# The four heads of a matrix memory in another order on TensorE, with gate tiles and convolution steps moved

**Profile.** The page is one execution under the profiler, slowest core; times in us unless marked ns, Lnnn a source line. Parts: engine busy times, 40 slices in busy tenths (PEclk is TensorE's granted clock), DMA queues, the critical chain, the costliest instruction groups (busy, mean ns, idle before and its releaser), DMA issues.

```text
span 3623.9 us, 63941 instructions
## 1 busy us (share of the span) xinstructions
PE 3330.0 (92%) x21656; PEld 3013.3 (83%) x21656; DVE 2347.5 (65%) x4945; ACT 1828.0 (50%) x3251; POOL 67.3 (2%) x131
## 2 busy tenths in 40 slices
PE   7889998998969899887999988999989999979999
PEld 6679877998959879776999976888769999968887
DVE  3656665652689734565577788666654777796665
ACT  3454455332525525534555576555545555585544
POOL 0200020000000000000000000000000000000000
PEclk9899999998979999998999999999979999999999
DMA  5235533555515463333555521655425555505554
GB/s 181 70 117 183 183 119 117 177 183 195 175 41 169 140 218 123 126 122 105 177 183 181 184 87 64 203 193 194 169 66 170 183 181 182 171 0 180 192 194 152
DMA packets 149526, 548.16 MB, mean 151 GB/s; under 512 B 16666, under 2 KB 16714, under 8 KB 148880
## 3 DMA queue, kind: packets, MB, share of 16 engines
q1 hardware_dynamic: 143136, 521.21, 42.7%
q0 software_dynamic: 6256, 25.12, 1.9%
HBM read 543.06 MB, written 3.20 MB: 151 GB/s over the span
## 4 chain that ended last, share of the span: by engine, by line
PE 52%; issue 35%; DVE 10%; ACT 3%; POOL 0%; DMA 0%; DVEq 0%; ACTq 0%; POOLq 0%
PE bank L534 15%; PE bank L535 15%; PE bank L536 14%; DVE acc L2081 2%; DVE ring_low L466 1%; PE bank L1186 1%; PE bank L2023 1%; PE bank L2602 1%; DVE second_hot L3727 1%; PE bank L594 1%; DVE first_hot L3722 1%; PE bank L1334 1%; PE bank L1323 1%; PE bank L821 0%; ACT work_tok L612 0%
## 5 line engine op out<-in xcount | busy, mean ns | idle before, releaser
L466 DVE TENSOR_TENSOR ring_low<-ring,ring_high 128x1024 fp32r<-128x1024 f32 x943 | 1144.6, 1223 | 575.2 <-ACT ring_high L460 571.5
L534 PE MATMUL bank<-h_feat_low,ring_high 128*128 128x256 f32 x4032 | 1154.8, 286 | 29.6 <-DVE ring_low L466 18.6
L535 PE MATMUL bank<-h_feat_high,ring_low 128*128 128x256 f32 x4032 | 1148.5, 285 | 0.0
L536 PE MATMUL bank<-h_feat_high,ring_high 128*128 128x256 f32 x4032 | 1148.0, 285 | 0.0
L460 ACT ACTIVATE ring_high<-ring 128x1024 fp32r<-128x1024 f32 x943 | 980.7, 1051 | 111.7 <-PE bank L536 101.9
L534 PEld LDWEIGHTS bank<-h_feat_low,ring_high 128*128 128x128 f32 x4032 | 781.7, 194 | 38.0 <-DVE ring_low L466 21.0
L535 PEld LDWEIGHTS bank<-h_feat_high,ring_low 128*128 128x128 f32 x4032 | 781.7, 194 | 2.6
L536 PEld LDWEIGHTS bank<-h_feat_high,ring_high 128*128 128x128 f32 x4032 | 781.5, 194 | 0.0
L534 PE MATMUL bank<-ring_low,hid_high 128*128 128x512 f32 x1280 | 500.4, 391 | 5.3 <-DVE hid_low L3758 4.4
L535 PE MATMUL bank<-ring_high,hid_low 128*128 128x512 f32 x1280 | 499.9, 391 | 0.0
L536 PE MATMUL bank<-ring_high,hid_high 128*128 128x512 f32 x1280 | 499.4, 390 | 0.0
(11 more groups left out here) (541 smaller groups left out, 3769.7 us busy)
## 6 DMA issues: line engine op xcount, KB each, us to landing
ring<-stream SPq DMA_DIRECT2D x994, 512.0 KB, 3.3
row<-rows POOLq DMA_DIRECT2D x16, 512.0 KB, 5.1
bias_c<-bias_by_distance POOLq DMA_DIRECT2D x1, 3072.0 KB, 14.3
mem<-mem POOLq DMA_DIRECT2D x2, 1024.0 KB, 5.3
x_kept<-x_tok POOLq DMA_DIRECT2D x2, 1024.0 KB, 5.8
x_tok<-x_kept POOLq DMA_DIRECT2D x2, 1024.0 KB, 5.9
bias_a<-bias_by_distance POOLq DMA_DIRECT2D x1, 1536.0 KB, 9.0
x_tok<-x POOLq DMA_DIRECT2D x1, 1024.0 KB, 5.4
```

The source lines that it names most:

```text
L466: V.tensor_tensor(self.low[:, g % RING, :], self.ring[:, g % RING, :], self.high[:, g % HIGH, :].bitcast(F32), ALU.subtract).then_inc(self ...
L534: T.matmul(out, lh, rl, start=start, stop=False, **kw)
L535: T.matmul(out, ll, rh, start=False, stop=False, **kw)
L536: return T.matmul(out, lh, rh, start=False, stop=stop, **kw)
```

**Timings so far.**

- time, median of 3 runs: 3623.67 us (3616.12 to 3628.48)
- profiled execution: time, span: 3625.7 us, 3623.9 us
- granted TensorE clock, whole span: 0.961
- busy share of the span: PE, DVE, ACT: 92%, 65%, 50%
- heads, 1018 to 1070 us: PE busy, DVE busy, granted clock: 34.19 us, 39.77 us, 0.63
- output norm to gates, 1070 to 1089 us: PE busy, DVE busy, granted clock: 11.24 us, 17.56 us, 0.71
- conformer norm, 1207 to 1240 us: PE busy, DVE busy, granted clock: 25.01 us, 20.25 us, 0.79
- one rounding of a tile on ACT (L460), mean: 1051 ns
- one split of a tile on DVE (L466), mean: 1223 ns

**Reference program.**

```python
qk = silu(causal_dwconv(concat([aq, ak]), mlstm_conv_w, mlstm_conv_b))      # 4 taps
mq, mk = split(qk, 2)
# per head (one chunk of 256 tokens), mlstm_chunkwise:
dmat = where(causal, bcum[:, None] - bcum[None, :] + ic[None, :], -inf)
m_t  = max(bcum + m, max(dmat))
w    = exp(dmat - m_t[:, None])
sqk  = (q @ k.T) * w
den  = sum(sqk, -1)
h    = (sqk @ v) / max(abs(den), exp(-m_t))[:, None]
# all heads
hf   = (h - mean(h)) * rsqrt(var(h) + 1e-5)
y_a  = sigmoid(ao) * (hf * mlstm_norm) * silu(az)
u    = causal_dwconv(ba * sigmoid(bb), conf_dw_w, conf_dw_b)                 # 31 taps
y_b  = silu(layernorm(u)) * silu(bz)
merged = sigmoid(mg0) * (y_a @ w_branch0) + sigmoid(mg1) * (y_b @ w_branch1) + ...
```

**Patch.** In TensorE's order the scores of heads 0 and 1 come first, and then the scores of head h+2 stand between turn and values of head h. ScalarE's exponents and VectorE's decays move with them. Four tiles of the first gate's projection are issued ahead of the turn of the normed output, which gets the banks 4 to 7; their rounding and splitting stand before the norm's statistics. In VectorE's head loop 42 convolution steps are issued in place of 76, and 40 are issued in the query projection, where there were none. Tiles of the value projection are rounded and split four ahead, before the gate rows; four tiles of what follows the conformer are rounded and split inside its norm.

```diff
 Mlstm.__init__
-        self.t_y = Turn(c, KT, lambda j, k: self.hr[:, k, j * P:(j + 1) * P], "dve")
         self.g_ao = GateInto(c, ACT.Sigmoid, col(c, "bin_ao", 0, 8), y, ready)
+        self.t_y = Turn(c, KT, lambda j, k: self.hr[:, k, j * P:(j + 1) * P], "dve", banks=(4, 5, 6, 7))
 Mlstm.pe
-        for h in range(4):
+        def scores(h):
 ...
+        def turn(h):
 ...
+        def values(h):
 ...
+        scores(0)
+        scores(1)
+        for h in range(4):
+            turn(h)
+            if h + 2 < 4:
+                scores(h + 2)
+            values(h)
+        for j in range(4):
+            self.g_ao.proj.pe(T, j)
         self.t_y.pe(T, self.normed.end())
-        self.g_ao.pe(T)
+        for j in range(4, KT):
+            self.g_ao.proj.pe(T, j)
         self.g_az.pe(T)
 Mlstm.act
+        c.round_through(A, self.w_av.g + 3)
         self.act_silu(A, 0, 3)
 ...
+        exponent(0)
+        exponent(1)
         for h in range(4):
 ...
+            if h + 2 < 4:
+                exponent(h + 2)
+        c.round_through(A, self.g_ao.proj.g + 3)
         A.wait_ge(*self.var.end())
 Mlstm.dve
-        self.p_aq.split_ahead(V)
+        split_with(self.p_aq, V, conv, 5)
         split_with(self.p_ak, V, self.convs[0])
-        c.split_through(V, self.p_if.g + AHEAD)
+        c.split_through(V, self.w_av.g + 3)
 ...
-            conv.dve(V, 5)
+        def weigh(h):
 ...
-            conv.dve(V, 14)
+        def out(h):
 ...
+        decay(0)
+        decay(1)
+        conv.dve(V, 2)
+        for h in range(4):
+            weigh(h)
+            conv.dve(V, 7)
+            if h + 2 < 4:
+                decay(h + 2)
+            conv.dve(V, 3)
+            out(h)
+
+        c.split_through(V, self.g_ao.proj.g + 3)
         V.wait_ge(*self.out.end())
 Conformer
-        c.top = top
+        c.top, self.next_tile = top, c.tile
 Conformer.act
+        c.round_through(A, self.next_tile + 3)
         A.wait_ge(*self.var.end())
 Conformer.dve
+        c.split_through(V, self.next_tile + 3)
         V.wait_ge(*self.var_summed.end())
```

More of the change, by code:

```diff
@@ L2230, in pe @@
         T.wait_ge(*self.silu.end())
-        for h in range(4):
+        def scores(h):
             b = h % 2
-            gb, sp, tb, ob = c.ps[b], c.ps[2 + b], c.ps[4 + b], c.ps[6 + b]
+            gb, sp = c.ps[b], c.ps[2 + b]
             if h >= 2:
@@ L2246, in pe @@
             ins.then_inc(self.scored.sem, 1)
+        def turn(h):
+            b = h % 2
             T.wait_ge(*self.weighted.at(2 * h + 1))
@@ L2253, in pe @@
                 for k in range(NT):
-                    ins = T.transpose(tb[:, kk * S + k * P:kk * S + (k + 1) * P], self.wt[b][:, k, kk * P:(kk + 1) * P],
-                                      c.ident[:, :])
+                    ins = T.transpose(c.ps[4 + b][:, kk * S + k * P:kk * S + (k + 1) * P],
+                                      self.wt[b][:, k, kk * P:(kk + 1) * P], c.ident[:, :])
             ins.then_inc(self.turned.sem, 1)
+        def values(h):
+            b = h % 2
             T.wait_ge(*self.copied.at(h))
@@ L2263, in pe @@
                 for kk in range(NT):
-                    ins = T.matmul(ob[:, k * S:(k + 1) * S], self.sT[b][:, kk, k * P:(k + 1) * P],
+                    ins = T.matmul(c.ps[6 + b][:, k * S:(k + 1) * S], self.sT[b][:, kk, k * P:(k + 1) * P],
                                    self.v[:, kk, h * S:(h + 1) * S], start=kk == 0, stop=kk == 1)
             ins.then_inc(self.valued.sem, 1)
+        scores(0)
[7 more added lines that the diff above has]
+            self.g_ao.proj.pe(T, j)
         self.t_y.pe(T, self.normed.end())
-        self.g_ao.pe(T)
+        for j in range(4, KT):
+            self.g_ao.proj.pe(T, j)
         self.g_az.pe(T)
@@ L2309, in act, with exponent @@
         A.wait_ge(*self.cols_made.end())
+        def exponent(h):
+            A.wait_ge(*self.decay.at(h))
+            for k in range(NT):
+                wt = self.wt[h % 2][:, k, :]
+                A.activation(wt, wt, ACT.Exp, bias=self.cl[:, 0, k, h:h + 1]).then_inc(self.exp.sem, 1)
+        exponent(0)
+        exponent(1)
         for h in range(4):
             b = h % 2
[L2312 to L2315, removed]
             A.wait_ge(*self.turned.at(h))
@@ L2354, in dve, with decay @@
         V.wait_ge(*self.l_causal.end())
-        for h in range(4):
-            b, den = h % 2, self.den[:, h, 2:4]
+        def decay(h):
+            b = h % 2
             V.wait_ge(*self.scored.at(h))
@@ L2367, in dve @@
                                        self.den[:, h, k:k + 1]).then_inc(self.weighted.sem, 1)
-            conv.dve(V, 14)
+        def out(h):
+            b, den = h % 2, self.den[:, h, 2:4]
             V.wait_ge(*self.abs.at(h))
```

**Forecast.** Neither engine is full in the heads, a serial chain; from the gates on VectorE is the limit. Heads -7.0, tail -2.0, conformer norm -2.8 and costs +1.0 sum to -10.8 us: 3613 us, between 3604 and 3624.

**Outcome.** New time over old: 0.9954, so close to no change.

The changed kernel takes 3607.57 us (median of 8 runs, 3601.45 to 3614.00) against 3625.89 us before (8 runs, 3616.12 to 3631.92). The ratio is 0.9954 with a 95% interval of 0.9939 to 0.9970: 16.7 us faster, between 11 and 22. The profiled execution after took 3614.0 us, the longest of the eight, and its span is 3612.2 us.

What follows compares the result with a forecast made beforehand.

Steps and rivals of the forecast that it cites:

- The heads gain 5.1 us by the order: Head loop: 2.7 us leave the last three heads' path, about 1.0 us behind the previous drain is added: 3 x 1.7 us.
- A denser TensorE gets a higher clock: Head loop: one set of scores more reaches 2.4 GHz, 1.99 us in place of 3.78, a gain of about 1.9 us.
- Filling TensorE's 9.11 us before the turn shortens nothing by itself: Norm and gates: VectorE, busy for all 41.00 us with the gate tiles, is the limit, so filling TensorE's wait gains nothing.
- The tail gains the 2.0 us: End of the convolution: six steps fewer are left, so TensorE's 2.0 us wait for the last one goes: -2.0 us.
- Two more tiles in the conformer's norm gain 2.8 us: Conformer norm: two tiles of 2.9 us fill the 6.3 us split-tile wait, rounding and splitting cost about 3: -2.8 us.
- The 40 steps in the query projection cost 1.0 us: Query projection: the added convolution steps make its VectorE slightly slower than TensorE: +1.0 us.
- The way to the other side: TensorE stays at 1.2 GHz: heads gain only 1.5 us, gate tiles delay the turn by 10; about 3629 us; slower: 0.08.

**Why the prediction was right, and what it had in the wrong place.**

The time was forecast as 3613 us, between 3604 and 3624, from a sum of -10.8 us. Measured were 3607.57 us and -16.7 us (11 to 22): the right side, inside the range, and the sum some 6 us short. Part of that is luck: the sum left out a gain that the moved convolution steps bring in the heads, and it counted 2.8 us for the conformer's norm that the times do not show.

The main cause of the outcome is that VectorE's convolution steps were moved and the heads put into a new order; by the traces most of the gain, 10.1 of 17.8 us, is in the head loop. Moving 40 steps into a projection where VectorE was idle half the time, 34 of them out of the head loop and six from the tail, made the kernel 8.3 us faster when done alone (ratio 0.9977, 0.9967 to 0.9987). The new order of the heads on top of that brought it to 16.0 us (0.9956, 0.9943 to 0.9970), with nothing else of the change, and the whole change gives 16.7 us. The split between the two is less sure than the total: with the rest of the change in place, going back to the old order cost only 0.0010 of the ratio (3.6 us), and putting the steps back cost 0.0032 (11.6 us), while the medians of the kernel with the steps alone and of the one with steps and order lie 12.9 us apart. The steps are thus worth 8 to 12 us and the order 4 to 13, each with some 5 us of uncertainty. Nor was the head loop's part of the steps' gain separated from the tail's by a run; in the trace with the steps alone the heads are 7.1 us shorter, the tail and the sums behind it 4.0.

Surer than the lengths are TensorE's waits in the heads, for the weighing and for the copy: 16.4 us before, 12.5 with the steps moved alone, 14.4 with the whole change but all 76 steps back in the loop, and 9.6 with steps and order.

Point by point:

- *The heads gain 5.1 us by the order, since 2.7 us of decay, exponent and steps leave the path, and 1.9 by the clock: 7.0.* The term was mis-sized: the heads took 54.02 us before and 43.88 after, 10.1 less. The step that failed is that it priced the order only and gave the 34 steps nothing of their own. With the steps moved alone, in the old order, the heads already took 46.94 us: TensorE's waits for the weighing fell from 13.7 to 9.8 us, and its matmuls took 33.4 us in place of 36.3 at a granted clock of 0.75 in place of 0.63. The 3.9 us are what the ten steps of 0.40 us took that had stood ahead of a weighing; the other 24 stood behind one and had ended within 0.3 us of the values. The order itself then took 2.9 us of waits away, for the weighing and for the copy, and not 5.1; with the steps put back into the new order, 18 of them (7.21 us) stood between the weighing of head 2 and its drain.
- *A denser TensorE gets a higher clock.* The runs do not show this as a rule. The clock in the heads was 0.68 to 0.81 in the seven kernels with fewer waits, against 0.63 in the one trace before; but among the seven it was highest (0.81) where 14.4 us of waits were left and lowest (0.68) where 9.2 were. Nor did one more set of scores run at 1.99 us: two of the four did before, and in the trace after the change none of the four sets of scores ran wholly at 2.4 GHz, and the values and turns did better (2.79, 2.62, 1.99 and 3.48 us a set of values, 3.44 to 3.78 before). The Trainium skill, "TensorE: Matmul & The Clock Gate", Part 1 (The HAM clock gate), says that the clock gate has two states, 1.2 and 2.4 GHz, and that the number of slow matmuls at a kernel's start differs from run to run of the same kernel. The traces agree with the first: a set of scores takes 1.99 or 3.78 us, or a mixture. In the middle of this kernel they show something like the second: the same head loop took 39.2 us at 0.78 in one kernel and 43.3 us at 0.68 in another.
- *Filling TensorE's 9.11 us before the turn shortens nothing by itself, as VectorE limits the gates.* This held. With all gate tiles behind the turn the ratio was 0.9955 against 0.9954, and norm and gates took 61.8 us against 60.75.
- *The tail gains the 2.0 us that TensorE waited for the last steps.* It gained 2.4 us on VectorE (six steps fewer, 4.82 us for twelve before and 2.47 for the six after), and the wait of 2.05 us went. The sums behind it also ran at a higher clock, 3.69 us in place of 5.32; in the whole change the two splits inside the norm use that up (mean to variance 6.93 us, 6.84 before).
- *Two more tiles in the conformer's norm gain 2.8 us.* In the traces they gain 1.8 to 2.4 (39.00 to 39.60 us without them in three kernels, 37.18 with); their splits hold the norm up by 1.7 us (mean to variance 6.93 against 5.21), where about 3 was reckoned. The times show no loss without them (0.9945, 0.9929 to 0.9962), so the gain is below what they can tell.
- *The 40 steps in the query projection cost 1.0 us.* From the clearing of the pads ahead of the first step to the gate pre-activation the change lost 0.35 us (48.07 us before, 48.42 after). With the steps alone the value projection then took 25.70 us in place of 24.66, 1.4 us together; with its tiles split ahead, as in the whole change, the two stretches around it lost 0.16 us, 0.5 together.
- *The way to the other side: a low clock pushes the four gate tiles past the norm.* It did not happen: they ran at a granted clock of 0.95, and the turn had no wait.

The case meets the condition of a sentence of the Trainium skill, "Perfetto Trace Analysis", section Optimizing Scalar/DVE Operations: "If Scalar/Vector aren't saturated, but are causing bubbles on other engines, breaking up instructions may allow work to be completed sooner." VectorE was busy for 40.09 of 54.10 us in the heads, and TensorE waited 13.7 us for it; here the filler was moved rather than broken up, and the wait went to 9.8.

What stays open: between the gates and the conformer's mean the traces show 2.0 us (1.16 ahead of the first product of merge 0 and 0.88 behind the last convolution step) that went in every kernel tried, with steps moved or not. Both go with a lower granted clock before: 0.88 ahead of that product before and 0.94 in the seven other kernels, and the four last sums took 2.06 us before against 1.13 with all steps back, behind the same wait of 2.05 us. There is only one trace of the kernel before, so whether the change or that one execution made the difference is not shown.

**What to carry to other kernels.**

Filler work that an engine does while it waits is not free because its busy share is low: price each portion by whether it ends before the result that the other engine needs, and move the portions that end later to a stage where that engine is idle beside a full TensorE. Here ten of 34 moved steps stood on the way to a result, and they account for the 3.9 us of waits that went; moving those ten alone was not tried. A new order of the chain comes on top: the whole change with the filler left in the loop gave 5 us, filler moved alone 8, and filler moved and order together 16 with nothing else. An idle stretch of TensorE was worth nothing where another engine limited the stage behind it.

**What the runs showed of the hardware.**

TensorE's clock makes one trace a poor price for a short stage with many waits: the same head loop took 43.9, 43.3, 43.3 and 39.2 us in four kernels, at granted clocks of 0.73, 0.68, 0.68 and 0.78. Its waits hardly differ from one trace to the next (8.1, 7.8, 7.8 and 8.2 us for the weighing; 9.8 in both kernels with the old order and the steps moved), so the waits of a stage can be compared between single traces, and its length only over several. Fewer waits did not mean a higher clock: the loop with 14.4 us of waits ran its 96 matmuls in 29.2 us, two with 9.2 us of waits in 33.1.

A wait can cost twice. Where TensorE stood still for 2.05 us ahead of the last sums of the convolution, the sixteen matmuls of the squares behind took 5.32 us (before) and 5.14 us (all steps back in the head loop); where it did not, in six kernels, they took 3.69 us.
